# Hybrid mLSTM and pooling block on eight cores: q weights without the split, and the x buffers released as they are consumed

## The chip, the cores and the metric

The kernel runs on the 8 cores of one Trainium2 chip, every core with the same program. Core c computes the 64 tokens that end at token 64(c+1) and reads all weights itself; nothing is exchanged. The metric is the device time of one execution, that of the slowest core. An execution's time is a little longer than the span of its slowest core, from the first to the last instruction.

## The reference, cut to what matters

All data are float32; the block has 512 tokens of width 2048.

```python
xn = rms_norm(h, g_mix_pre)
proj = xn @ w_in                       # 2048 x (q 1024, k 1024, v 1024, o 1024, gates 16, u 1024)
q, k, v, o, gi, gf, u = split(proj)
q, k = split(silu(causal_depthwise_conv(concat(q, k), w_qk_conv)))   # 4 taps along the tokens
cell = mlstm_chunkwise(q, k, v, log_i, log_f)                        # 8 heads x 128
h_ml = sigmoid(o) * rms_norm(cell, g_mlstm)
h_pool = multiscale_pool(u, w_pool, pool_scale)    # trailing means over 2, 4, 8, 16 tokens
h = h + rms_norm(concat(h_ml, h_pool) @ w_out, g_mix_post)
h = h + rms_norm(square(relu(rms_norm(h) @ w_ff1)) @ w_ff2, g_ff_post)
h = h + rms_norm((p @ w_ple_proj) * sigmoid(rms_norm(h) @ w_ple_gate), g_ple_post)
```

The q of a core's 64 tokens needs the projection of these 64 and of the 3 tokens before them, for the convolution. The k and the gates are needed for all tokens up to the core's last one.

## The kernel before, in words

**The stream.** All weights come as 414 units of 128 x 1024 floats (512 KB), in the order of UNIT_ORDER (lines 73 to 96). A unit has a name and a number: (k0,3) is the fourth unit of the first half of the k weights. Lines 56 to 59 (OWN_BANK, K0_OWN, OWN_STEPS) say which psB bank each of the core's own products has, and which units of o, q and u follow each k unit. After the k units come the rest of u1, the pooling weights, outp (the pooled half of w_out), then eight steps of a token unit x, two v units and one outp unit; then outh, ple, the two feed-forward matrices in turns, and the gate.

**Buffers.** 52 buffers in kinds (SLOTS, line 102): nine "raw" that are there from the start, and others that take the place of tensors no longer needed: "e" (in kf), "l", seven "x" (where the normalised tokens xx lay, which k and q units read), "h", "b", "o", "g", "k", "n", "p", "y", "m", and six "w" (where the split buffers lay). FREE_AT (line 125) has the unit at which each comes free; for "x" it is XX_END, after q1's last unit. ring() gives each unit a buffer beforehand. SyncE issues all loads in the order of the units (lines 365 to 408); before each it waits until the buffer's previous unit is consumed, so a load that waits holds all behind it. Ahead of unit U_FF+14 it also issues the load of x_own into hT, for which it waits for (outh,3).

**Split units.** k0, k1, q0, q1 and x are multiplied as two parts: ScalarE copies the unit to a high part wh (line 850), VectorE subtracts it to get the low part wl (line 1066), and TensorE makes three matmuls (three(), lines 450 to 453): high by high, high by low, low by high. There are WS = 3 buffers for such pairs. The raw buffer of a split unit is free as soon as its low part is made. Calls of lows(name, j) in the programs of ScalarE and VectorE say when, in their written order, the splits up to three ahead are made; upto(min(j + 1, 5)) does so while the x tiles are coming in (lines 873 and 1101).

**Own units.** The o units are multiplied unsplit: two fp32 matmuls a unit, the 64 own tokens as the stationary operand, in two halves of the columns of the array (wide_unit, line 588). A q unit before: six matmuls a unit with 128 tokens as the stationary operand, which hold the 64 tokens and the 3 before them. After the last unit ScalarE copies the bank to ts (own_copy, line 896) and TensorE turns it (own_turn, line 544): q by four transposes, the others by matmuls with comb, which also add the two halves. For q, VectorE makes the convolution from the bank (q_rows, line 1237).

**Order around the change.** TensorE's program is written by hand (lines 639 to 710): k0 units with o0 between them from k0,4 on; k1 units with q0, o1, q1 and u0 between them; turns after the unit where they can be done; then u1. Between k0 and k1, TensorE waits until VectorE has scaled k0's banks (k_scale(0)), which comes behind the gates' chain on VectorE (lines 1178 to 1211), which starts from TensorE's matmuls after k0,5 (lines 644 to 649).

Of the kernel before, what the change touches and what calls it, by code (L numbers as in the profile page):

```python
# [108 lines left out]
def split(u):  # L109

    return UNIT_ORDER[u][0] in ("k0", "k1", "q0", "q1", "x")
# [4 lines left out]
XX_END = 1 + max(UNIT["k1", 7], UNIT["q1", 7])  # L116
SHORT = {"e": UNIT["k1", 5], "l": UNIT["outh", 3], "h": UNIT["outh", 3], "o": UNIT["outh", 15], "b": UNIT["ff1", 7]}
X_OWN = U_FF + 14
# [5 lines left out]
        "h": XX_END, "o": UNIT["o1", 7] + 1, "b": XX_END}  # L124
FREE_AT = [W_LAST[(_i - SLOT_AT["w"]) % WS] + 1 if _k == "w" else FREE[_k] for _i, _k in enumerate(SLOT_KIND)]
# [39 lines left out]
def build(nc, stream, gate_t, x_t, x_tok, x_own, params, edge, p_t, out_t):  # L165
    ctx = ExitStack()
    with ctx:
# [22 lines left out]
        comb = sb("comb", [P, T])  # L190
        eps = sb("eps", [P, 1])
# [41 lines left out]
        sb("gap", [P, 512], F32, heads)  # L233
# [21 lines left out]
        with wide:  # L255
# [14 lines left out]
        psum = ky[:, 0, :].rearrange("p (h t) -> p h t", t=T)  # L270
        nsb = scratch[:, 0:1024]
# [14 lines left out]
            pool_f mixp_f o_sig sg_ready xg_ready em_mm gw_in gw_ready gates_mm den_read  # L286
# [11 lines left out]
         pool_f, mixp_f, o_sig, sg_ready, xg_ready, em_mm, gw_in, gw_ready, gates_mm, den_read,  # L298
# [46 lines left out]
        def wait_low(eng, u):  # L345

            eng.wait_ge(low_ready, LOW_COUNT[u])
# [101 lines left out]
        def _(pe):  # L449
# [63 lines left out]
            def own_unit(name, j):  # L513

                u = UNIT[name, j]
                out = psB[:, S * OWN_BANK[name]:S * (OWN_BANK[name] + 1)]
                if j == 0:
                    pe.wait_ge(*{"o0": (xo_ready, 1), "q0": (gate_sb, 1), "o1": (own_read, 1), "q1": (gate_done, 1),
                                 "u0": (own_read, 2), "u1": (own_read, 3)}[name])
                    if name == "u0":  # L520
                        pe.wait_ge(xg_ready, 1)
                if name[0] == "o":
                    wide_unit(u, out, xo[:, :, 0:T], (2 * j, 2 * j + 1), j == 0, j == 7)
                    return
                if name[0] == "u":
                    slot, use, _ = RAW_RING[u]
                    pe.wait_ge(raw_in[slot], 16 * (use + 1))
                    for i in range(2):
                        for k in range(2):
                            mm = pe.matmul(out[T * k:T * (k + 1), 256 * i:256 * (i + 1)],  # L530
                                           xg[:, 2 * int(name[1]) + i, 2 * j + k, :],
                                           raw_of(u)[:, S * k + 256 * i:S * k + 256 * (i + 1)],
                                           start=j == 0 and i == 0, stop=j == 7 and i == 1)
                    mm.then_inc(unit_done, 1)
                    return
                wait_low(pe, u)
                for k in range(2):
                    kt = 2 * j + k
                    w = hi_of(u)[:, S * k:S * (k + 1)], lo_of(u)[:, S * k:S * (k + 1)]
                    first, last = kt == 0, kt == KT - 1  # L540
                    mm = three(out, x_of(kt, 0, P), w, first, last)
                mm.then_inc(unit_done, 1)

            def own_turn(name):

                i = list(OWN_BANK).index(name)
                pe.wait_ge(ts_ready, i + 1)
                out = psB[:, S * OWN_BANK[name]:S * (OWN_BANK[name] + 1)]
                for n in range(NT):
                    src = ts[:, P * n:P * (n + 1)]  # L550
                    if name[0] == "q":
                        mm = pe.transpose(out[:, P * n:P * (n + 1)], src, ident[:, :])
                    else:
                        mm = pe.matmul(out[:, T * n:T * (n + 1)], src, comb[:, :], start=True, stop=True)
                mm.then_inc(own_mm, 1)

            def scores(b, jp):

                if jp == 0:
                    pe.wait_ge(k_done, NT * (b + 1))  # L560
                    pe.wait_ge(q_done, b + 1)
                if b == 0:
                    pe.wait_ge(*((p_f, 1) if jp else (em_ready, 1)))
# [75 lines left out]
            for i in range(8):  # L639
                window_unit("k0", i)  # L640
                if i == 3:
                    gate_columns()
                    stat()
                if i == 5:

                    pe.wait_ge(gate_sb, 1)
                    pe.wait_ge(row_ready, 2)
                    pe.matmul(psB[0:H, S:2 * S], gsel[:, 0, :], gsb[:, :], start=True, stop=True)
                    pe.matmul(psB[0:H, 0:S], gsel[:, 1, :], gsb[:, :], start=True, stop=True).then_inc(gate_f, 1)
                for name, j in K0_OWN.get(i, ()):  # L650
                    own_unit(name, j)

            for i in range(8):
                window_unit("k1", i)
                if i == 0:
                    own_turn("o0")
# [7 lines left out]
                elif i == 1:  # L664

                    pe.wait_ge(dw_arg, 1)
                    for h in range(H):
                        mm = pe.matmul(psB[:, S + T * h:S + T * (h + 1)], nsel[:, h, :], gem[:, :],
                                       start=True, stop=True)
                    mm.then_inc(em_mm, 1)  # L670
                elif i == 4:
                    own_turn("q0")
                elif i == 5:
                    own_turn("o1")
                elif i >= 6:
                    scores(0, i - 6)
# [3 lines left out]
            own_turn("q1")  # L680
# [158 lines left out]
        def _(act):  # L839
# [28 lines left out]
            for j in range(KT // 2):  # L868
# [4 lines left out]
                upto(min(j + 1, 5))  # L873
# [17 lines left out]
            def o_sigmoid(b):  # L891
                act.wait_ge(own_read, 2 * b + 1)
# [3 lines left out]
            def own_copy(name):  # L896
# [8 lines left out]
                src = psB[:, S * OWN_BANK[name]:S * (OWN_BANK[name] + 1)]  # L905
                if name[0] == "q":
                    act.activation(ts[:, :], src, ACT.Copy, scale=tokf[:, 0:1]).then_inc(ts_ready, 1)
                else:
                    act.activation(ts[:, :], src, ACT.Copy).then_inc(ts_ready, 1)
# [15 lines left out]
            lows("k0", 6)  # L925
# [3 lines left out]
            act.activation(gab[:, :], gab[:, :], ACT.Ln, bias=1.0).then_inc(gate_ln, 1)  # L929
            lows("k0", 7)  # L930
            own_copy("o0")
            lows("q0", 0)
            lows("k1", 1)
# [3 lines left out]
            lows("q0", 3)  # L937
# [5 lines left out]
            lows("k1", 2)  # L943
            k_silu(1)
            lows("k1", 3)
            k_silu(2)
            own_copy("q0")
            lows("q1", 0)
            k_silu(3)
            own_copy("o1")  # L950
            lows("k1", 5)
            q_silu(0)
            lows("k1", 6)
            lows("k1", 7)
            own_copy("q1")
# [3 lines left out]
            q_silu(1)  # L959
# [98 lines left out]
        def _(dve):  # L1058
# [19 lines left out]
            dve.wait_ge(consts, 4)  # L1078
            dve.tensor_tensor(comb[:, :], ident[:, 0:T], ident[:, T:P], ALU.add).then_inc(consts, 1)
# [14 lines left out]
            for j in range(KT // 2):  # L1094
# [6 lines left out]
                upto(min(j + 1, 5))  # L1101
# [61 lines left out]
            def o_rows(b):  # L1163
                dst = sg[:, NT * b:NT * (b + 1), :]
                dve.wait_ge(own_mm, 2 * b + 1)
# [45 lines left out]
            k_scale(0)  # L1211
            lows("k1", 0)
# [14 lines left out]
            o_rows(0)  # L1227
            lows("q0", 1)
            k_conv(0)
            lows("k1", 1)  # L1230
            k_conv(1)
            lows("q0", 4)
            lows("k1", 2)
            k_conv(2)
            lows("q0", 6)
            lows("k1", 3)
            def q_rows(b):

                dve.wait_ge(own_mm, 2 * b + 2)
                if b:  # L1240
                    dve.wait_ge(q_done, b)
                y = own_tile(f"q{b}", P)
# [11 lines left out]
                dve.nop().then_inc(own_read, 1)  # L1254
# [31 lines left out]
            lows("k1", 4)  # L1286
            k_conv(3)
            lows("q1", 0)
            q_rows(0)
            lows("k1", 5)  # L1290
            dve.wait_ge(unit_done, UNIT["o1", 7] + 1)
            o_rows(1)
            lows("q1", 3)
            dve.wait_ge(dw_ready, 1)
            lows("k1", 6)
            weigh(0, 0)
# [4 lines left out]
            q_rows(1)  # L1301
# [203 lines left out]
```

## Time and profile before

| | us |
|---|---|
| median of 3 runs (lowest, highest) | 741.68 (740.49, 742.43) |
| profiled execution | 742.36 |
| span of its slowest core, core 4 | 740.6 |
| spans of the eight cores | 731.9 to 740.6 |
| busy in the span: TensorE, VectorE, ScalarE | 637.2, 206.0, 120.8 |
| moved by DMA | 223.38 MB, mean 302 GB/s |

A profile is of one execution. Line numbers with L are those of the kernel before. A matmul in fp32 is two instructions in the profile; in fp32r it is one. "L451", "L452" and "L453" are the three matmuls of a split unit, wherever it is called. The busy times of matmuls overlap, so the cost of a group is read from the start of its first to the start of what follows.

### The profile page before, as it was taken

To read this page: it belongs to the slowest core of one execution; us is meant where nothing else is said; L and a number is where in the kernel's file an instruction comes from. 1 tells how busy PE (TensorE), PEld (TensorE's weight loads), DVE (VectorE), ACT (ScalarE), POOL (GpSimd) and SP (SyncE) were. 2 spreads that over 40 slices of the span, in tenths; PEclk is the share of its full clock that TensorE was granted. 3 is DMA by queue.
4 is the path that set the end of the run, shared out by engine and by line. 5 is a ranking of instruction groups with operands and counts; after the bars stand their busy time and mean duration, and the time that the engine had idled before them with its cause. 6 is when DMAs were issued, how large, how long until landed. Compare 5 with 4: busy or idle time off the path is not lost.

```text
span 740.6 us, 7582 instructions; the slowest of 8 cores (731.9 to 740.6 us)
## 1 busy us (share of the span) xinstructions
PE 637.2 (86%) x3166; PEld 316.7 (43%) x3166; DVE 206.0 (28%) x323; ACT 120.8 (16%) x174; POOL 5.2 (1%) x13
## 2 busy tenths in 40 slices
PE   7999899999899998999987677777777776779985
PEld 6765676777567775533321121121111111115523
DVE  6878784537445211310000000000000000001313
ACT  5722153411341111110000000000000000001201
POOL 0100000000000000000000000000000000000000
PEclk9999899999799999999999999999999999999999
DMA  8975369988999999999999999999999999999992
GB/s 244 332 225 193 115 198 304 280 252 244 334 341 320 340 319 300 336 340 319 336 326 333 339 330 336 328 332 338 330 338 325 334 332 327 336 335 330 332 329 86
DMA packets 64801, 223.38 MB, mean 302 GB/s; under 512 B 9208, under 2 KB 9464, under 8 KB 64768
## 3 DMA queue, kind: packets, MB, share of 16 engines
q1 hardware_dynamic: 64768, 222.91, 91.9%
q8 instruction: 25, 0.41, 0.2%
q14 instruction: 8, 0.07, 0.0%
HBM read 222.36 MB, written 0.52 MB: 301 GB/s over the span
## 4 chain that ended last, share of the span: by engine, by line
DMA 48%; PE 42%; DVE 4%; SPq 3%; issue 1%; ACT 1%; DVEq 0%; ACTq 0%
DMA raw_x<-stream 15%; DMA raw<-stream 10%; PE psB L593 10%; DMA raw_w<-stream 8%; DMA raw_y<-stream 5%; PE psA L451 5%; PE psA L452 5%; PE psA L453 5%; PE psA L593 4%; DMA raw_k<-stream 3%; DMA ky<-stream 3%; DMA raw_g<-stream 3%; DMA xin<-x_t 2%; SPq L390 2%; PE psA L508 2%; PE psB L530 2%
## 5 line engine op out<-in xcount | busy, mean ns | idle before, releaser
L1392 DVE SCALAR_TENSOR_TENSOR qf<-psA,rowp 128x256 f32<-128x256 f32 x16 | 6.8, 425 | 312.3 <-PE psA L608 312.3
L1021 ACT ACTIVATE hs<-psA 128x512 f32<-128x512 f32 x16 | 9.6, 598 | 322.0 <-PE psA L593 322.0
L451 PE MATMUL psA<-xx,wh 128*128 128x512 f32 x128 | 53.0, 414 | 5.9 <-DVE wl L1066 3.3
L453 PE MATMUL psA<-xx,wl 128*128 128x512 f32 x128 | 52.0, 406 | 0.0
L452 PE MATMUL psA<-xx,wh 128*128 128x512 f32 x128 | 52.0, 406 | 0.0
L593 PE MATMUL psB<-raw,qf 128*64 128x512 f32 x116 | 30.6, 614 | 8.1 <-DMA raw<-stream 7.9
L593 PE MATMUL psA<-raw,zf 128*64 128x512 f32 x104 | 27.5, 612 | 9.1 <-DMA raw<-stream 8.9
L451 PEld LDWEIGHTS psA<-xx,wh 128*128 128x128 f32 x128 | 24.9, 195 | 18.2 <-DVE wl L1066 6.7
L593 PE MATMUL psA<-raw_x,zf 128*64 128x512 f32 x96 | 24.8, 608 | 8.8 <-DMA raw_x<-stream 8.8
L850 ACT ACTIVATE wh<-raw 128x1024 fp32r<-128x1024 f32 x22 | 23.1, 1054 | 51.7 <-PE psA L453 45.0
L1066 DVE TENSOR_TENSOR wl<-raw,wh 128x1024 fp32r<-128x1024 f32 x22 | 26.7, 1221 | 9.5 <-ACT wh L850 9.3
L453 PEld LDWEIGHTS psA<-xx,wl 128*128 128x128 f32 x128 | 24.8, 194 | 6.1
L452 PEld LDWEIGHTS psA<-xx,wh 128*128 128x128 f32 x128 | 24.8, 194 | 5.6
L451 PE MATMUL psA<-ph,wh 128*128 128x512 f32 x64 | 26.1, 407 | 0.0
L593 PE MATMUL psB<-raw_w,qf 128*64 128x512 f32 x80 | 21.3, 614 | 5.3 <-DMA raw_w<-stream 5.3
L452 PE MATMUL psA<-pl,wh 128*128 128x512 f32 x64 | 25.4, 396 | 0.0
L453 PE MATMUL psA<-ph,wl 128*128 128x512 f32 x64 | 25.4, 396 | 0.0
L593 PE MATMUL psB<-raw_x,qf 128*64 128x512 f32 x72 | 19.4, 615 | 6.0 <-DMA raw_x<-stream 6.0
L593 PE MATMUL psA<-raw_w,zf 128*64 128x512 f32 x72 | 18.6, 607 | 5.6 <-DMA raw_w<-stream 5.6
L608 PEld LDWEIGHTS psA<-comb,hs 128*128 128x128 f32 x128 | 15.5, 191 | 13.0 <-issue 12.2
L608 PEld LDWEIGHTS psA<-comb,ysb 128*128 128x128 f32 x128 | 15.5, 191 | 12.2 <-issue 9.7
L593 PEld LDWEIGHTS psA<-raw,zf 128*64 128x64 f32 x104 | 5.7, 135 | 30.4 <-DMA raw<-stream 22.5
(287 smaller groups left out, 877.3 us busy)
## 6 DMA issues: line engine op xcount, KB each, us to landing
raw<-stream SPq DMA_DIRECT2D x125, 512.0 KB, 18.6
raw_x<-stream SPq DMA_DIRECT2D x61, 512.0 KB, 19.0
raw_w<-stream SPq DMA_DIRECT2D x42, 512.0 KB, 18.6
raw_k<-stream SPq DMA_DIRECT2D x32, 512.0 KB, 19.1
raw_g<-stream SPq DMA_DIRECT2D x31, 512.0 KB, 18.8
raw_p<-stream SPq DMA_DIRECT2D x28, 512.0 KB, 19.1
raw_n<-stream SPq DMA_DIRECT2D x24, 512.0 KB, 19.1
raw_l<-stream SPq DMA_DIRECT2D x16, 512.0 KB, 8.6
```

The lines of the kernel that those rows point to most:

```text
L390: sp.dma_start(raw_of(u), source).then_inc(raw_in[slot], 16)
L451: pe.matmul(out, a[0], b[0], start=first, stop=False)
L452: pe.matmul(out, a[0], b[1], start=False, stop=False)
L453: return pe.matmul(out, a[1], b[0], start=False, stop=last)
L508: mm = pe.matmul(psA[T * k:T * (k + 1), S * (2 + b) + P * h:S * (2 + b) + P * (h + 1)], yt[:, j % 2, k, a:a + T], raw_of(u)[:, S * k + P * ...
L530: mm = pe.matmul(out[T * k:T * (k + 1), 256 * i:256 * (i + 1)], xg[:, 2 * int(name[1]) + i, 2 * j + k, :], raw_of(u)[:, S * k + 256 * i:S ...
L593: mm = pe.matmul(out[T * k:T * (k + 1), :], x[:, kt, :], raw_of(u)[:, S * k:S * (k + 1)], start=first, stop=last)
L608: mm = pe.matmul(out[:, i, :], src[:, P * i:P * (i + 1)], comb[:, :], start=True, stop=True)
L850: act.activation(hi_of(u), raw_of(u), ACT.Copy).then_inc(hi_ready, 1)
L1021: act.activation(hs[:, c % 2, :], psA[:, S * (c % 2):S * (c % 2 + 1)], ACT.Copy).then_inc(hs_ready, 1)
L1066: dve.tensor_tensor(lo_of(u), raw_of(u), hi_of(u).bitcast(F32), ALU.subtract).then_inc(low_ready, 1)
L1392: link(dve.scalar_tensor_tensor(out=r, in0=hidden_tile(c), scalar=0.0, in1=over_tiles(rowp[:, 1, :], NT), op0=ALU.max, op1=ALU.mult))
```

## The change

- q0 and q1 are no longer split. For each unit, two fp32 matmuls multiply the 64 own tokens as for o. After every second unit, four more fp32 matmuls (the halo) multiply 16 tokens ahead of the own ones, of which three are used, by four weight tiles, at output partitions 0, 32, 64 and 96 of a second bank (HALO_BANK). Both units' buffers are free only then.
- The turn of q is four matmuls with comb and four with the new sel (3 columns), from ts and a new tile ts2. The row factor is now applied to q by one product on VectorE (into qx), not by the copy.
- The seven x buffers are free one after the other: after k1,0 (two), k1,1 (two), k1,2 (two) and k1,3.
- Order: o0 is spread 3, 3, 2 over k0,4 to k0,6; its turn is ahead of k1,0. Then o1 follows k1,0 and k1,1, q0 follows k1,2 and k1,3, q1 follows k1,4 and k1,5, and u0 follows k1,6 and k1,7, four units each. Only k units are now in the ring of the three split buffers.
- While the x tiles come in, the splits are made at other steps (upto, in ScalarE's and in VectorE's program). x_own is loaded ahead of unit U_FF+26.

```diff
-OWN_BANK = {"o0": 3, "q0": 2, "o1": 3, "q1": 0, "u0": 2, "u1": 3, "p0": 2, "p1": 3}
-SCORE_BANK = 1
-K0_OWN = {_i: [("o0", 2 * _i - 8), ("o0", 2 * _i - 7)] for _i in range(4, 8)}
-OWN_STEPS = {"q0": (0, (3, 2, 2, 1)), "o1": (1, (2, 2, 2, 2)), "q1": (4, (2, 2, 2, 2)), "u0": (5, (3, 3, 2))}
+OWN_BANK = {"o0": 3, "o1": 3, "q0": 2, "q1": 1, "u0": 0, "u1": 3, "p0": 0, "p1": 3}
+HALO_BANK = {"q0": 0, "q1": 3}
+SCORE_BANK = 2
+K0_OWN = {4: [("o0", 0), ("o0", 1), ("o0", 2)], 5: [("o0", 3), ("o0", 4), ("o0", 5)], 6: [("o0", 6), ("o0", 7)]}
+OWN_STEPS = {"o1": (0, (4, 4)), "q0": (2, (4, 4)), "q1": (4, (4, 4)), "u0": (6, (4, 4))}
...
-    return UNIT_ORDER[u][0] in ("k0", "k1", "q0", "q1", "x")
+    return UNIT_ORDER[u][0] in ("k0", "k1", "x")
...
-X_OWN = U_FF + 14
+X_OWN = U_FF + 26
...
-FREE_AT = [W_LAST[(_i - SLOT_AT["w"]) % WS] + 1 if _k == "w" else FREE[_k] for _i, _k in enumerate(SLOT_KIND)]
+FREE_AT = [W_LAST[(_i - SLOT_AT["w"]) % WS] + 1 if _k == "w" else
+           UNIT["k1", (_i - SLOT_AT["x"]) // 2] + 1 if _k == "x" else FREE[_k] for _i, _k in enumerate(SLOT_KIND)]
...
-                wait_low(pe, u)
+                slot, use, _ = RAW_RING[u]
+                pe.wait_ge(raw_in[slot], 16 * (use + 1))
                 for k in range(2):
...
-                    mm = three(out, x_of(kt, 0, P), w, first, last)
-                mm.then_inc(unit_done, 1)
+                    pe.matmul(out[T * k:T * (k + 1), :], xo[:, 2 * j + k, 0:T], raw_of(u)[:, S * k:S * (k + 1)],
+                              start=j == 0, stop=j == 7)
+                if j % 2:
+                    halo = psB[:, S * HALO_BANK[name]:S * (HALO_BANK[name] + 1)]
+                    for i in range(4):
+                        mm = pe.matmul(halo[32 * i:32 * i + 16, :], xo[:, 2 * j - 2 + i, T:NO],
+                                       raw_of(u - 1 + i // 2)[:, S * (i % 2):S * (i % 2 + 1)],
+                                       start=j == 1, stop=j == 7)
+                    mm.then_inc(unit_done, 2)
...
-                        mm = pe.transpose(out[:, P * n:P * (n + 1)], src, ident[:, :])
+                        pe.matmul(out[:, P * n:P * n + T], src, comb[:, :], start=True, stop=True)
+                        mm = pe.matmul(out[:, P * n + T:P * n + T + CONV - 1], ts2[:, P * n:P * (n + 1)], sel[:, :],
+                                       start=True, stop=True)
...
-                upto(min(j + 1, 5))
+                upto((1, 2, 2, 3, 3, 4, 4, 5)[j])
...
-                    act.activation(ts[:, :], src, ACT.Copy, scale=tokf[:, 0:1]).then_inc(ts_ready, 1)
+                    act.activation(ts2[:, :], psB[:, S * HALO_BANK[name]:S * (HALO_BANK[name] + 1)],
+                                   ACT.Copy).then_inc(ts2_ready, 1)
...
-                y = own_tile(f"q{b}", P)
+                y, n = qx, T + CONV - 1
+                dve.tensor_tensor(qx, own_tile(f"q{b}", P)[:, :, 0:n], row[:, 0:n].unsqueeze(1).broadcast_to([P, NT, n]),
+                                  ALU.mult).then_inc(own_read, 1)
```

In TensorE's, ScalarE's and VectorE's programs the turns, copies, o_rows, q_rows, k_conv and lows calls are put in the new order; o_rows(0) comes just behind k_scale(0), and q_rows(1) ahead of weigh(0, 0).

## Rows read from the trace of the kernel before

**Rows 1.** Cores: span, and mean granted clock of TensorE.
```profile
core 4: 740.6 us, clock 0.984
core 5: 739.7 us, clock 0.988
```
**Rows 2.** Windows of core 4: stretch, its length, busy (instructions) by engine, clock, DMA, GB/s.
```profile
77.50:170.50 93.00, 92.25 (x445) 68.70 (x445) 51.83 (x72) 29.38 (x31) 0.00 (x0) 0.96 0.76 234
170.50:175.00 4.50, 4.50 (x28) 3.17 (x29) 4.18 (x7) 0.69 (x1) 0.00 (x0) 1.00 0.32 83
175.00:352.00 177.00, 172.93 (x1072) 105.49 (x1070) 57.05 (x92) 36.12 (x60) 0.00 (x0) 0.97 0.99 326
352.00:724.00 372.00, 289.21 (x1260) 85.50 (x1258) 25.73 (x52) 17.23 (x33) 0.00 (x0) 1.00 1.00 332
```
**Rows 3.** Loads into the x buffers, 172 to 175.2 us: issue ns, first and last start.
```profile
L390 SPq DMA_DIRECT2D raw_x<-stream x2: 328/379/430, 173.5 to 174.9; - x2
DMA to landing us min/median/max: 3.5/5.9/8.3
```
**Rows 4.** The first loads into the p buffers, core 4.
```profile
L390 SPq DMA_DIRECT2D raw_p<-stream x4: 328/593/652, 270.6 to 272.3; - x4
DMA to landing us min/median/max: 10.4/12.0/12.9
```
**Rows 5.** The same, core 5.
```profile
L390 SPq DMA_DIRECT2D raw_p<-stream x4: 328/502/780, 266.5 to 268.2; - x4
DMA to landing us min/median/max: 14.2/15.6/16.9
```
**Rows 6.** Timeline of TensorE: turn of q0, two o1 units, two q1 units, k1,5.
```profile
132.46 0.60 PE L552 MATMUL psB<-ident,ts 128*128 128x128 f32 x4
132.99 1.94 PE L593 MATMUL psB<-raw,xo 128*64 128x512 f32 x8
134.86 0.50 PE L451 MATMUL psB<-wh,xx 128*128 128x512 f32 x1
...
137.76 0.39 PE L451 MATMUL psA<-xx,wh 128*128 128x512 f32 x1
```
**Rows 7.** Timeline of TensorE: end of k0,3, gate columns, row sums, k0,4.
```profile
36.26 0.40 PE L453 MATMUL psA<-xx,wl 128*128 128x512 f32 x1
36.59 3.64 PE L635 MATMUL psB<-xin,ts 128*32 128x512 f32 x32
40.58 1.12 PE L622 MATMUL psB<-ky,ones 128*128 128x512 f32 x2 [0.35 <-DVE ky L1110]
41.54 0.95 PE L624 MATMUL psB<-ones,ky 128*128 128x2 f32 x8
42.35 0.48 PE L451 MATMUL psA<-xx,wh 128*128 128x512 f32 x1
```
**Rows 8.** Timeline of TensorE: the turn of u1, core 4 and core 5.
```profile
185.78 1.10 PE L554 MATMUL psB<-comb,ts 128*128 128x64 f32 x8 [0.70 <-ACT ts L909]
...
186.13 1.10 PE L554 MATMUL psB<-comb,ts 128*128 128x64 f32 x8 [0.70 <-ACT ts L909]
```
**Rows 9.** Groups of the page: the copies and subtractions of the split.
```profile
L850 ACT ACTIVATE wh<-raw 128x1024 fp32r<-128x1024 f32 x22 | 23.1, 1054 | 51.7 <-PE psA L453 45.0
L1066 DVE TENSOR_TENSOR wl<-raw,wh 128x1024 fp32r<-128x1024 f32 x22 | 26.7, 1221 | 9.5 <-ACT wh L850 9.3
```
**Rows 10.** Waits of TensorE, 42 to 180 us: in total, times, longest.
```profile
PE psA L451 <- DVE scratch L1118: 2.6, 1, 2.6
PE psB L451 <- DVE wl L1066: 0.7, 1, 0.7
```
**Rows 11.** Windows, 187 to 198 us, core 4 and core 5.
```profile
187.00:198.00 11.00, 9.67 (x34) 5.39 (x34) 5.09 (x10) 4.19 (x9) 0.00 (x0) 0.53 1.00 334
...
187.00:198.00 11.00, 9.55 (x71) 6.95 (x71) 6.25 (x12) 5.13 (x11) 0.00 (x0) 1.00 1.00 333
```

More of the change, by code:

```diff
@@ L190, in build @@
         comb = sb("comb", [P, T])
+        sel = sb("sel", [P, CONV - 1])
         eps = sb("eps", [P, 1])
@@ L232, in build @@
         pp = sb("pp", [P, H, T], F32, heads)
-        sb("gap", [P, 512], F32, heads)
+        ts2 = sb("ts2", [P, S], F32, heads)
         emx = sb("emx", [P, H, T], F32, heads)
@@ L517, in own_unit @@
                 if j == 0:
-                    pe.wait_ge(*{"o0": (xo_ready, 1), "q0": (gate_sb, 1), "o1": (own_read, 1), "q1": (gate_done, 1),
-                                 "u0": (own_read, 2), "u1": (own_read, 3)}[name])
+                    pe.wait_ge(*{"o0": (xo_ready, 1), "o1": (own_read, 1), "q0": (gate_done, 1), "q1": (own_read, 2),
+                                 "u0": (ts2_ready, 1), "u1": (ts2_ready, 2)}[name])
+                    if name == "q1":
+                        pe.wait_ge(em_ready, 1)
                     if name == "u0":
@@ L548, in own_turn @@
                 out = psB[:, S * OWN_BANK[name]:S * (OWN_BANK[name] + 1)]
+                if name[0] == "q":
+                    pe.wait_ge(ts2_ready, int(name[1]) + 1)
                 for n in range(NT):
@@ L562, in scores @@
                 if b == 0:
-                    pe.wait_ge(*((p_f, 1) if jp else (em_ready, 1)))
+                    pe.wait_ge(*((p_f, 1) if jp else (own_read, 3)))
                     bank = psB[:, S * SCORE_BANK:S * (SCORE_BANK + 1)]
@@ L651, in _ @@
                     own_unit(name, j)
+            own_turn("o0")
             for i in range(8):
@@ L670, in _ @@
                     mm.then_inc(em_mm, 1)
+                elif i == 2:
+                    own_turn("o1")
                 elif i == 4:
                     own_turn("q0")
-                elif i == 5:
-                    own_turn("o1")
-                elif i >= 6:
+                elif i == 6:
+                    own_turn("q1")
+                if i >= 6:
                     scores(0, i - 6)
@@ L905, in own_copy @@
                 src = psB[:, S * OWN_BANK[name]:S * (OWN_BANK[name] + 1)]
+                act.activation(ts[:, :], src, ACT.Copy).then_inc(ts_ready, 1)
                 if name[0] == "q":
-                    act.activation(ts[:, :], src, ACT.Copy, scale=tokf[:, 0:1]).then_inc(ts_ready, 1)
-                else:
-                    act.activation(ts[:, :], src, ACT.Copy).then_inc(ts_ready, 1)
+                    act.activation(ts2[:, :], psB[:, S * HALO_BANK[name]:S * (HALO_BANK[name] + 1)],
+                                   ACT.Copy).then_inc(ts2_ready, 1)
             def pooled_copy(b):
@@ L929, in _ @@
             act.activation(gab[:, :], gab[:, :], ACT.Ln, bias=1.0).then_inc(gate_ln, 1)
+            own_copy("o0")
             lows("k0", 7)
-            own_copy("o0")
-            lows("q0", 0)
-            lows("k1", 1)
+            lows("k1", 0)
             act.wait_ge(dw_arg, 2)
@@ L936, in _ @@
             act.activation(dws, dws, ACT.Exp).then_inc(dw_ready, 1)
-            lows("q0", 3)
+            lows("k1", 1)
             act.wait_ge(em_mm, 1)
@@ L943, in _ @@
             lows("k1", 2)
+            own_copy("o1")
             k_silu(1)
@@ L946, in _ @@
             k_silu(2)
+            k_silu(3)
             own_copy("q0")
-            lows("q1", 0)
-            k_silu(3)
-            own_copy("o1")
+            lows("k1", 4)
+            q_silu(0)
             lows("k1", 5)
-            q_silu(0)
+            own_copy("q1")
             lows("k1", 6)
+            q_silu(1)
             lows("k1", 7)
-            own_copy("q1")
             own_copy("u0")
@@ L958, in _ @@
             pooled_copy(0)
-            q_silu(1)
             k_silu(5)
@@ L1078, in _ @@
             dve.wait_ge(consts, 4)
+            link(dve.tensor_tensor(sel[:, :], ident[:, 0:CONV - 1], ident[:, 32:32 + CONV - 1], ALU.add))
+            for i in (2, 3):
+                link(dve.tensor_tensor(sel[:, :], sel[:, :], ident[:, 32 * i:32 * i + CONV - 1], ALU.add))
             dve.tensor_tensor(comb[:, :], ident[:, 0:T], ident[:, T:P], ALU.add).then_inc(consts, 1)
@@ L1211, in _ @@
             k_scale(0)
+            o_rows(0)
             lows("k1", 0)
@@ L1284, in o_gain @@
                 dve.tensor_tensor(dst, dst, gains(C_MLSTM, NT * b, NT * (b + 1)), ALU.mult).then_inc(sg_ready, 1)
-            lows("k1", 4)
-            k_conv(3)
-            lows("q1", 0)
             q_rows(0)
             lows("k1", 5)
-            dve.wait_ge(unit_done, UNIT["o1", 7] + 1)
-            o_rows(1)
-            lows("q1", 3)
             dve.wait_ge(dw_ready, 1)
             lows("k1", 6)
+            q_rows(1)
             weigh(0, 0)
@@ L1300, in _ @@
             k_conv(4)
-            q_rows(1)
             k_conv(5)
```

35 lines of the change are left out of this document (15 added, 20 removed).

## The prediction

> **What bounds the kernel now.** I read the cores first: the slowest, core 4, spans 740.6 us, core 5 is 0.9 us below it [rows 1]. The profiled execution took 742.36 us, 1.76 us more than that span and 0.68 us more than the median of the three runs, 741.68; the sums below are made on spans and carried over with +1.76 − 0.68 = +1.1 us.
>
> Then the stages of core 4 [rows 2]. From 352 to 724 us the DMA engines are busy all the time (share 1.00, 332 GB/s) and TensorE for 289 of 372 us: there the weight stream is the bound, one 512 KB unit every 524,288 B / 332 GB/s = 1.58 us. From 175 to 352 us both are full: DMA 0.99, TensorE 173 of 177. Before that TensorE alone is full (92.25 of 93 us from 77.5 to 170.5) and the DMA engines are not: from there to 175 us they stand idle for 0.24 × 93 + 0.68 × 4.5 = 25 us. The bytes do not change, so the end moves by as much of this idle time as is removed, and by nothing else, as long as TensorE stays ahead of the stream in the last stage.
>
> Why do they idle? The queue waits for buffers. At 173.5 us, just after the last q1 unit, the first raw_x load is issued and lands 3.5 us later: the queue was empty [rows 3]. At that moment the seven x buffers and the h and b buffers all come free. From there the queue fills up, and the next place where buffers are short is the four p buffers, which wait for the last token unit (x,7). On core 4 they are issued at 270.6 us and the first lands 10.4 us later [rows 4]; on core 5 at 266.5 and 14.2 us [rows 5]. With an empty queue it would be about 3.5 us [rows 3]. So the stream can be only 10.4 − 3.5 = 6.9 us (core 4) or 10.7 us (core 5) earlier before x,7 holds it up. Every us that TensorE reaches x,7 later comes off that.
>
> **What the change gives the stream.** The x buffers are released pairwise after k1,0, k1,1, k1,2 and one after k1,3, instead of all after q1: some 90, 75, 65 and 50 us earlier. Seven units of 1.58 us are 11 us of transfers that can be done in idle time. I followed the ring of buffers unit by unit with the durations below; by the first v units the stream is about 11 to 12 us ahead. The q units hold their raw buffers longer than before (till TensorE has read them in pairs, not till they are split), and four o1 units now stand between two k units; both are in that count. Then the p buffers cap the lead. So x,7 decides.
>
> **What it costs TensorE up to x,7.** Term by term:
> - q units. Before, one unit is 6 matmuls of 128x512; two units take 137.76 − 134.86 = 2.90 us [rows 6]. After, a unit is two fp32 matmuls of 64 columns like the o units, two of which take 134.86 − 132.99 = 1.87 us [rows 6], and each pair adds four halo matmuls of 16 columns in four column groups. The nearest row is the gate columns: 32 instructions in four groups of 32 take 3.64 us, 0.91 us for four matmuls (two instructions each) [rows 7]. So a pair is 1.87 + 0.91 = 2.78 against 2.90: −0.12 × 8 = −1.0 us. The work is not less: "unsplit" saves TensorE nothing.
> - Changes of shape. From the last k0,3 matmul at 36.26 to the first gate column there are 0.33 us [rows 7], where the pitch within a shape is 2.90 / 12 = 0.24 [rows 6]: 0.10 us each, rounded up. Two more per pair, 16 in all: +1.6 us (between 0 and 1.6).
> - The turns of q. Four transposes took 132.99 − 132.46 = 0.53 us [rows 6]. Now four matmuls of 64 columns, 8 instructions that take 1.10 us to the end of the last [rows 8], so about 0.93 until the next can start, and four of 3 columns, like the ones of 2 columns: 8 instructions in 42.35 − 41.54 = 0.81 [rows 7]. 1.74 − 0.53 = +1.2, twice: +2.4 us.
> - The x stage. The fifth split (k0,4) moves from j=4 to j=7, so between the landing of the last x tile and the row sums ScalarE has one more copy of 1.05 us and VectorE one more subtraction of 1.22 us [rows 9]. In core 4 TensorE waits for these sums at 40.58 already (0.35 us) [rows 7]. k0,3 also gets its split later. Bounds 0 (TensorE has queued work) and 2.3 (both in full); I take +1.1, since the two engines work in a pipe and only the longer counts.
> - The gate chain starts one o0 unit (0.93 us) later (three instead of two after k0,4), and k1,0 waits for the end of this chain on VectorE (2.6 us) [rows 10]: +0.9. In return the turn of o0 (0.93, as above) now lies in that wait: −0.9. The wait itself stays, about 2.6 us.
> - The wait of q0 for its split, 0.7 us [rows 10], goes: −0.7.
> - Off the path: 16 copies of 1.05 us on ScalarE and 16 subtractions of 1.22 us on VectorE [rows 9]. They were hidden already: ScalarE is busy 29 and VectorE 52 of 93 us there [rows 2]. The extra copies of the halo (two), the q_rows product (two) and the four-step build of sel are under 1 us each and hidden under k units of 5.7 us.
> - The load of x_own moves 12 units back, 12 × 1.58 = 19 us. Should it come late for the first residual sum, TensorE waits there, with the stream full behind it [rows 2]: no cost up to some us.
> Sum: −1.0 + 1.6 + 2.4 + 1.1 + 0.9 − 0.9 − 0.7 = +3.4 us. Bounds: 0.7 (no shape cost, x stage hidden) to 5.
>
> A rule of the Trainium skill speaks against the halo term. "TensorE: Matmul & The Clock Gate", Part 3: Packing small matmuls, gives 2.38× for three matmuls packed in column groups, not 3×; by that a packed group costs 1.26 of a single one, 1.21 us against the single 0.96 [rows 7], 0.3 us more than my 0.91, and the sum would be 2.4 us larger. The gate columns here show 3.64 us for four groups of four, so this trace does not agree and I stay with it.
>
> **The result of the sum.** Gain = (latency of the first p load) − 3.5 − 3.4. Core 5: 14.2 − 6.9 = 7.3, to 732.4 us. Core 4: 10.4 − 6.9 = 3.5, to 737.1. But core 4 reached x,7 late for a reason of its own: between 187 and 198 us its TensorE had a granted clock of 0.53 (mostly the 1.2 GHz level), core 5 had 1.00 (2.4 GHz) [rows 11], after short waits for the copies of ts on both. The turn of u1 starts at 185.78 and 186.13 us [rows 8]; from there core 4 needs 84.8 us to x,7 [rows 4], core 5 80.4 [rows 5]: the fall costs 4.4 us. Before, this cost nothing, since the DMA lead covered it; afterwards it counts in full. Without it core 4 ends at 740.6 − 7.9 = 732.7.
> Forecast: the slowest core spans 732.7, so 733.8 us; I say 734.0.
>
> **Rivals.**
> - A, the clock falls again on a slow core: 737.1 + 1.1 = 738.2 us. For it: the waits that precede it stay, and core 4 showed it. Against: core 5, with the same waits, did not. Part of the "faster" cases.
> - B, slower: the halo matmuls do not run beside each other, since 16 columns are not the 32 of the gate columns. Place: the eight halo groups. Price: four single ones at 0.96 [rows 7] are 3.84 instead of 0.91, 8 × 2.93 = +23.4 us; x,7 on core 4 comes 26.8 us later against 6.9 of room: 740.6 + 19.9 = 760.5, time about 761. It decides from 6.9 − 3.4 = 3.5 us more than my sum, 1.35 us a group. For it: no row has 16 columns; against: the column group is set by where the output starts, and that is the same.
> - C, slower: TensorE waits in the k1 stage for splits. With three split buffers, k1,2 is split only after ScalarE's exp of the decay weights, and each k unit's buffer is refilled in the queue's order, behind loads that wait for others. Laid out with k units of 24 × 0.24 = 5.7 us, own units of 0.93 and splits of 1.05 + 1.22 us [rows 6, 9], each split comes out at least 5 us ahead of its use. If five k units waited 2.5 us each, x,7 would be 15.9 us later against 11.3 of room: 4.6 us slower, about 746.
> - D, x,7 is not what holds the stream, and the full lead of 11 us is kept: 740.6 − 11 + 1.1 = 730.7. Possible if TensorE is later by nothing (the mean clock is 0.96 from 77.5 to 170.5 [rows 2], so 0.04 × 93 = 3.7 us of it could come back).
> - E, no change: the idle time is only moved behind x,7 because TensorE is 7 us later. 741.7.
>
> **Numbers.** Forecast case (731 to 736) 0.48; A (736 to 739.4) 0.18; D 0.09; E and partial losses 0.08; B 0.06; C and other slower cases 0.11. A measurement tells 0.3%, 2.2 us, from no change. Faster 0.77, same 0.07, slower 0.16. The range that holds 8 in 10 reaches from D to small losses of C: 729.5 to 743; the likeliest case's own is 731 to 736.
>
> **What would show it.** In the profile after: the landing of the first raw_p load about 3.5 us after issue (the stream held by x,7), and x,7 done 3 to 4 us later than before on cores with equal clocks; no buffer wait that empties the queue between 115 and 165 us; DMA share above 0.9 from 115 us on; halo groups at 0.9 us; a turn of q at 1.7 us; TensorE's wait before k1,0 still near 2.6 us. If the p loads land more than 6 us after issue, the cap was elsewhere; if TensorE waits for VectorE or DMA in the k1 stage by more than 3 us in all, C holds; if the DMA engines idle as much as before ahead of 175 us, the account is wrong at its root.

## The result, and the profile after

The changed kernel takes 734.09 us (median of 4 runs, 733.48 to 734.75); the kernel before took 742.05 us beside it. The ratio is 0.989, 95% interval 0.9862 to 0.9919: 8 us less, between 6 and 10. The forecast was 734.0. The profiled execution took 733.85 us. Some executions of any of these programs, the one before included, run several per cent longer; the ratios here and below leave them out, the medians do not. That the number was met is partly luck: two terms were missed in opposite directions, and the traces and runs below show which.

The cores of the changed kernel:

```profile
core 4: 729.3 us, clock 0.987
core 5: 726.1 us, clock 0.995
core 7: 732.1 us, clock 0.986
```

Core 7 is now the slowest; before, its span was 738.7 us. Core 5 gained 13.6 us and core 4 11.3 against [rows 1], core 7 only 6.6; over all eight cores it is from nothing (core 3) to 13.6 us, 7.8 on average. Such differences of one core also hold how early it began in either execution: from one to the other the first gate column of core 3 came 2.9 us later, that of core 1 4.1 us earlier. Windows (columns as in [rows 2]) of the changed kernel, the first five of core 7, the last of core 5:

```profile
77.50:170.50 93.00, 93.00 (x482) 57.04 (x481) 35.32 (x71) 15.61 (x20) 0.00 (x0) 0.97 0.79 252
170.50:175.00 4.50, 4.50 (x43) 3.35 (x44) 4.43 (x8) 0.00 (x0) 0.00 (x0) 1.00 0.90 255
175.00:352.00 177.00, 172.34 (x1090) 104.32 (x1088) 54.34 (x78) 35.59 (x59) 0.00 (x0) 1.00 0.98 325
...
262.00:266.00 4.00, 4.00 (x30) 3.14 (x30) 0.75 (x1) 0.69 (x1) 0.00 (x0) 1.00 0.45 165
262.00:282.00 20.00, 18.11 (x152) 13.16 (x152) 3.52 (x5) 3.23 (x5) 0.00 (x0) 1.00 0.86 262
...
77.50:170.50 93.00, 93.00 (x504) 57.98 (x504) 36.92 (x73) 15.72 (x20) 0.00 (x0) 0.99 0.79 261
```

The same two windows of core 7 before, and its loads into the p buffers:

```profile
77.50:170.50 93.00, 92.23 (x442) 68.43 (x441) 50.38 (x71) 29.60 (x31) 0.00 (x0) 0.95 0.75 224
...
262.00:282.00 20.00, 18.10 (x151) 13.05 (x151) 3.52 (x5) 3.24 (x5) 0.00 (x0) 1.00 1.01 319
...
L390 SPq DMA_DIRECT2D raw_p<-stream x4: 328/580/767, 265.0 to 266.9; - x4
DMA to landing us min/median/max: 14.1/15.5/16.9
```

The idle time ahead of 175 us shrank: core 7 moved 224 GB/s in its first window before and 252 now, core 4 had 0.76 and 234 [rows 2]. From 115 to 175 us its DMA share is now 0.98 (0.95 on the lowest core), above the 0.9 that the forecast gave as a sign; what idle time is left lies ahead of 110 us. A new, short idle time stands at 262 to 266 us. It is the wait of the p buffers for x,7. Loads into them, core 5 and core 7 of the changed kernel:

```profile
L394 SPq DMA_DIRECT2D raw_p<-stream x4: 328/428/430, 262.2 to 263.5; - x4
DMA to landing us min/median/max: 3.3/5.6/7.6
...
L394 SPq DMA_DIRECT2D raw_p<-stream x4: 328/429/692, 265.2 to 266.5; - x4
DMA to landing us min/median/max: 4.1/7.6/9.5
```

Where core 5 had 14.2 us from issue to landing of the first load [rows 5], it has 3.3: the queue is empty when x,7 ends, as forecast.

TensorE of core 7 in the k1 stage of the changed kernel (start, duration in us, engine, line; L545 is the main part of a q unit, L551 its halo group, L566 and L567 the turn of q0):

```profile
120.51 0.40 PE L457 MATMUL psA<-xx,wl 128*128 128x512 f32 x1
120.83 1.94 PE L545 MATMUL psB<-kf,xo 128*64 128x512 f32 x8
122.70 1.05 PE L551 MATMUL psB<-kf,xo 128*16 128x512 f32 x8
123.68 1.94 PE L545 MATMUL psB<-raw,xo 128*64 128x512 f32 x8
...
132.23 0.33 PE L566 MATMUL psB<-comb,ts 128*128 128x64 f32 x2
132.40 0.34 PE L567 MATMUL psB<-sel,ts 128*128 128x3 f32 x2
132.60 0.41 PE L566 MATMUL psB<-comb,ts 128*128 128x64 f32 x2
...
134.01 1.94 PE L545 MATMUL psB<-raw_x,xo 128*64 128x512 f32 x8
```

A pair of q units takes 123.68 − 120.83 = 2.85 us, its halo group 123.68 − 122.70 = 0.98 with the change of shape in it, and the turn of q0 134.01 − 132.23 = 1.78. Between 42 and 180 us core 7's TensorE waits for one thing only (in total, times, longest):

```profile
PE psA L455 <- DVE scratch L1137: 2.8, 1, 2.8
```

### The profile page after: what moved, and what is told of

It is laid out like the page before. It is cut to its first block, busy times and chain, and to the rows that moved or that the text cites. A ratio compares the mean times of both kernels' runs of the same rounds, so it can differ in the third digit from the quotient of the medians.

```text
span 732.1 us, 7652 instructions; the slowest of 8 cores (726.1 to 732.1 us)
## 1 busy us (share of the span) xinstructions
PE 634.0 (87%) x3222; PEld 306.3 (42%) x3222; DVE 188.7 (26%) x312; ACT 104.7 (14%) x160; POOL 5.9 (1%) x13
## 4 chain that ended last, share of the span: by engine, by line
DMA 49%; PE 42%; DVE 4%; SPq 2%; issue 1%; ACT 1%; DVEq 0%; ACTq 0%
DMA raw_x<-stream 13%; DMA raw<-stream 10%; PE psB L609 10%; DMA raw_g<-stream 5%; PE psA L455 5%; DMA raw_w<-stream 5%; PE psA L456 5%; PE psA L457 5%; PE psA L609 4%; DMA raw_y<-stream 3%; DMA scratch<-stream 3%; DMA raw_p<-stream 3%; DMA raw_k<-stream 3%; DMA pin<-p_t 2%; DMA xin<-x_t 2%; PE psA L512 2%
## 5 line engine op out<-in xcount | busy, mean ns | idle before, releaser
L609 PE MATMUL psB<-raw_x,qf 128*64 128x512 f32 x88 | 24.5, 641 | 7.6 <-DMA raw_x<-stream 7.6
L609 PE MATMUL psA<-raw_w,zf 128*64 128x512 f32 x96 | 24.8, 608 | 5.4 <-DMA raw_w<-stream 5.2
L609 PE MATMUL psA<-raw_x,zf 128*64 128x512 f32 x80 | 21.1, 610 | 7.6 <-DMA raw_x<-stream 7.6
L609 PE MATMUL psA<-raw_p,zf 128*64 128x512 f32 x56 | 15.5, 645 | 7.3 <-DMA raw_p<-stream 7.3
L624 PEld LDWEIGHTS psA<-comb,hs 128*128 128x128 f32 x128 | 15.8, 194 | 14.1 <-issue 13.3
L609 PE MATMUL psB<-raw_g,qf 128*64 128x512 f32 x64 | 16.9, 611 | 5.2 <-DMA raw_g<-stream 5.2
L1082 DVE TENSOR_TENSOR wl<-raw,wh 128x1024 fp32r<-128x1024 f32 x15 | 18.3, 1223 | 10.0 <-ACT wh L867 9.7
L624 PEld LDWEIGHTS psA<-comb,ysb 128*128 128x128 f32 x128 | 15.5, 191 | 12.2 <-issue 9.7
L867 ACT ACTIVATE wh<-raw 128x1024 fp32r<-128x1024 f32 x15 | 15.8, 1051 | 24.0 <-DMA raw<-stream 19.1
## 6 DMA issues: line engine op xcount, KB each, us to landing
raw_x<-stream SPq DMA_DIRECT2D x72, 512.0 KB, 18.9
```

Source lines behind the costliest of these rows:

```text
L609: mm = pe.matmul(out[T * k:T * (k + 1), :], x[:, kt, :], raw_of(u)[:, S * k:S * (k + 1)], start=first, stop=last)
L624: mm = pe.matmul(out[:, i, :], src[:, P * i:P * (i + 1)], comb[:, :], start=True, stop=True)
L867: act.activation(hi_of(u), raw_of(u), ACT.Copy).then_inc(hi_ready, 1)
L1082: dve.tensor_tensor(lo_of(u), raw_of(u), hi_of(u).bitcast(F32), ALU.subtract).then_inc(low_ready, 1)
```

## Experiments

The ratios are to the kernel before, run beside each (medians 742.05 to 743.02); where median and ratio differ, the ratio is used. A change is one or two parts in a hundred here, and an interval is about 1.5 us wide to either side. "Gain" is (1 − ratio) × 742.

| kernel | median us | ratio (95% interval) | gain us |
|---|---|---|---|
| changed kernel | 734.1 | 0.989 (0.9862 to 0.9919) | 8.2 |
| late_x | 744.4 | 1.0023 (1.0002 to 1.0044) | −1.7 |
| split_q_step_x | 740.9 | 0.9973 (0.9956 to 0.9991) | 2.0 |
| own_only | 742.4 | 0.9995 (0.9982 to 1.0008) | 0.4 |
| release_own | 733.7 | 0.987 (0.985 to 0.9891) | 9.6 |
| own_back | 740.1 | 0.9956 (0.9938 to 0.9975) | 3.3 |
| delay_after | 740.9 | 0.997 (0.9955 to 0.9985) | 2.2 |
| delay_before | 747.4 | 1.0049 (1.003 to 1.0068) | −3.6 |
| x_stage_back | 734.1 | 0.9883 (0.9863 to 0.9903) | 8.7 |
| halo_last | 730.6 | 0.9828 (0.9804 to 0.9853) | 12.8 |
| rows_later | 730.3 | 0.983 (0.9806 to 0.9855) | 12.6 |
| release_own_rows | 730.3 | 0.9823 (0.9802 to 0.9843) | 13.1 |

**late_x: the changed kernel without the early release.**

```diff
-           UNIT["k1", (_i - SLOT_AT["x"]) // 2] + 1 if _k == "x" else FREE[_k] for _i, _k in enumerate(SLOT_KIND)]
+           UNIT["u0", 7] + 1 if _k == "x" else FREE[_k] for _i, _k in enumerate(SLOT_KIND)]
```

> The changed kernel, but all seven x buffers come free only after the last own unit of the k1 stage (u0,7), the moment at which they came free before the change; q units stay unsplit. Theory (the gain is DMA idle time taken out by the early release): the first x load is issued at about 172 us with an empty queue and lands 3 to 4 us later, the DMA engines idle some 25 us up to there, the first p load lands 10 us or more after its issue, and the time is 740 to 743, nearly that of before. Rival (the gain comes from the q units being unsplit, from less work on ScalarE, VectorE and TensorE): the time stays at 733 to 736.

The whole gain is gone, and 1.7 us more, which is a little above the range expected. The unsplit q units alone bring nothing. Core 2, the slowest of late_x:

```profile
77.50:170.50 93.00, 91.23 (x468) 55.30 (x469) 36.28 (x72) 15.61 (x20) 0.00 (x0) 0.96 0.62 201
```

The DMA engines are busy for 0.62 of the stage, less than the 0.76 before [rows 2]. That may be because the q units, read in pairs and not split early, keep their raw buffers longer; no run tells it apart. Another detail of the expectation missed: the queue is not empty when the x loads start (on core 5 from 175.6 us, with 8.8 us or more to landing).

**split_q_step_x: the early release alone, in the kernel before.**

```diff
-FREE_AT = [W_LAST[(_i - SLOT_AT["w"]) % WS] + 1 if _k == "w" else FREE[_k] for _i, _k in enumerate(SLOT_KIND)]
+FREE_AT = [W_LAST[(_i - SLOT_AT["w"]) % WS] + 1 if _k == "w" else
+           max(UNIT["k1", (_i - SLOT_AT["x"]) // 2], UNIT["q1", (_i - SLOT_AT["x"]) // 2]) + 1 if _k == "x" else
+           FREE[_k] for _i, _k in enumerate(SLOT_KIND)]
```

> The kernel before, q units still split, with one edit: x buffer i comes free after the k1 and the q1 unit that read its part of x last (q1,0 to q1,3, all in the middle of the k1 stage), some 25 to 40 us earlier than before. Theory: this alone carries the gain. x,7 ends where it did (263 to 268 us), the first p load lands about 3.5 us after issue, and each core gains its old latency less 3.5, that is 7 to 11 us: 731 to 735. Rival (the release needs the unsplit q units, or the unsplit itself is the gain): 739 to 742.

Only 2.0 us (between 0.7 and 3.3; one more execution of the same kernel, on another chip, took 739.4 us). The time lies in the rival's range, but not for the rival's reason: release_own below shows that the release needs no unsplit q, and yet it does not pay by itself. Nor did the first p loads land 3.5 us after issue, but 5.7 to 9.4 us on the eight cores. The waits of the DMA queue show why. Core 5, 262 to 300 us, in turn the kernel before, split_q_step_x and the changed kernel (L406, L408 and L410 issue x_own):

```profile
SPq L406 <- PE psB L593: 11.4, 1, 11.4
...
SPq L408 <- PE psB L595: 14.1, 1, 14.1
...
SPq L410 <- PE psB L609: 0.6, 1, 0.6
```

x_own must wait for outh,3, since the h buffer lies where it lands. In the kernel before it stands ahead of ff1,14, so the queue issued nothing for 11.4 us, with everything behind it. On core 4 of the same trace the wait is 12.2 us. It stood there to be read before the prediction, which reckons only with x_own coming late. On core 5 of the kernel before, ff1,14 is issued at 284.9 us and lands 9.3 us later:

```profile
L390 SPq DMA_DIRECT2D raw_k<-stream x2: 452/462/472, 284.9 to 286.1; - x2
DMA to landing us min/median/max: 9.3/10.4/11.6
```

So the room there was about 9.3 − 3.5 = 6 us on a core that had 10.7 at x,7 [rows 5]: a second hold, tighter than the first. It is so on every core: ff1,14 lands 6.2 to 11.7 us after its issue, on each of them at least 2 us less than the first p load (10.4 to 14.5).

**own_back: the changed kernel with x_own where it was.**

```diff
-X_OWN = U_FF + 26
+X_OWN = U_FF + 14
```

> The changed kernel with the load of x_own (and of the p input behind it) put back 14 units into the ff1 and ff2 stream instead of 26. Theory formed from the runs so far: there is a second place that holds the stream. x_own waits for outh,3, and the units behind it wait with it; in the kernel before, ff1,14 is issued only at 285 us, 13 us after the unit ahead of it, and lands 9.3 us later. With the stream 10 us earlier that place decides: ff1,14 is issued at 279 to 283 us with an empty queue and lands 5 to 7 us later than in the changed kernel, and the time is 739 to 741. Rival (what I forecast of this edit: the move costs and brings nothing): 733.5 to 735.

740.1 us, 4.9 us of the gain lost by the ratios: the theory of the second hold stands. Core 5 of own_back, the queue's wait for x_own and the issue of ff1,14, which lands 6.8 us later, at 291.2 us, where the changed kernel has it at 279.5:

```profile
SPq L410 <- PE psB L609: 12.5, 1, 12.5
...
L394 SPq DMA_DIRECT2D raw_k<-stream x2: 428/445/462, 284.4 to 284.9; - x2
DMA to landing us min/median/max: 6.8/7.5/8.3
```

**own_only and release_own: that edit alone, and both together, in the kernel before.**

```diff
-X_OWN = U_FF + 14
+X_OWN = U_FF + 26
```

with it, in release_own, the diff of split_q_step_x.

> The kernel before with x_own moved from 14 to 26 units and nothing else. Theory: its stream is 9 to 10 us late at that place anyway (ff1,14 lands 9.3 us after its issue, with other transfers still under way), so taking the hold away brings 0 to 1 us: 741 to 743. Rival (x_own alone was the gain): 735 to 738.

> The kernel before with q units split as before and two edits: x buffer i comes free after the k1 and the q1 unit that read its part of x last, and x_own moves from 14 to 26 units into the ff1 and ff2 stream. Theory with two holds (x,7 for the p buffers, outh,3 for x_own): these two edits alone carry the gain. x,7 ends at 264 to 268 us, ff1,14 is no longer issued 13 us after the unit ahead of it, and the time is 732 to 736. Rival (the unsplit q units bring some of it by themselves): 738 to 741, as with the early release alone.

2.0 us for the release, 0.4 for the move, 9.6 for both. That is the core of the case: each of two holds hides most of what the other costs. And release_own, with all of q still split, does as well as the changed kernel (0.987 and 0.989, intervals that overlap). No part of the gain is seen to belong to the unsplit q units, which only made it possible to free the x buffers some units earlier still. On core 5 of release_own there is no dip behind x,7:

```profile
262.00:282.00 20.00, 18.11 (x152) 13.35 (x152) 3.51 (x5) 3.24 (x5) 0.00 (x0) 1.00 1.00 330
```

**delay_after and delay_before: TensorE held up ahead of x,0.**

```diff
+            pe.wait_ge(pl_ready, 2 * TT)
+            keep_warm(24, psA[:, 0:P])
             for i in range(8):
                 token_unit(i)
```

> The changed kernel with 24 more 128x128 matmuls on TensorE just ahead of the first token unit (x,0), 5 to 6 us of work that nothing else needs. Theory (x,7 holds the stream): x,7 ends 5 to 6 us later and the time grows by nearly as much, to 739 to 740; the latency of the first p load stays near 3 to 4 us. Rival (x,7 is not what holds the stream): the time stays within 1.5 us of 734.

> The kernel before with the same 24 matmuls in the same place. Theory: its stream has 7 to 11 us of room at x,7, so 5 to 6 us cost nothing: 741 to 743, with the latency of the first p load down from 10 to 14 us to 5 to 9. Rival (TensorE's own time is the bound there, and any delay of it shows at the end): 747.

The added work takes 208.11 − 202.73 = 5.4 us. Core 5 of delay_after, timeline, window and p loads (L631 is the added work):

```profile
202.73 5.62 PE L631 MATMUL psA<-ones 128*128 128x128 f32 x48
208.11 0.48 PE L456 MATMUL psA<-ph,wh 128*128 128x512 f32 x1
...
262.00:282.00 20.00, 19.97 (x175) 15.41 (x175) 2.40 (x4) 1.88 (x3) 0.00 (x0) 1.00 0.53 189
...
L395 SPq DMA_DIRECT2D raw_p<-stream x4: 328/429/1002, 271.7 to 273.0; - x4
DMA to landing us min/median/max: 5.3/7.0/8.6
```

In the changed kernel it costs (0.997 − 0.989) × 742 = 5.9 us, one for one within the intervals: x,7 does hold the stream there, and rival D falls. In the kernel before I expected it free and it cost 3.6. The p loads had the room (5.4 to 9.8 us to landing, now), the second hold had less: on core 4 of delay_before x_own waits 12.9 us, and ff1,14 lands 6.6 us after its issue, on the eight cores 4.4 to 7.0 us. That this hold took all of the 3.6 us is likely and not shown; no run has the delay and x_own moved.

```profile
SPq L407 <- PE psB L594: 12.9, 1, 12.9
...
L391 SPq DMA_DIRECT2D raw_k<-stream x1: 465/465/465, 288.2 to 288.2; - x1
DMA to landing us min/median/max: 6.6/6.6/6.6
```

**x_stage_back: the splits of the x stage in their old order.**

```diff
-                upto((1, 2, 2, 3, 3, 4, 4, 5)[j])
+                upto(min(j + 1, 5))
```

(the same on ScalarE and VectorE)

> The changed kernel with the splits of the x stage in their old order (one weight unit after each pair of x tiles, the fifth at j=4 instead of j=7). My forecast charged this edit 1.1 us of TensorE: by that x,7 ends 1.1 us earlier and the time is 733.0. Theory by the traces of before and after, where TensorE needs the same time from the gate columns to the row sums: 733.5 to 734.7, no change.

734.1 us and 0.9883 against 0.989: no difference, though the intervals are too wide to tell 1.1 us. From the first gate column to the row sums TensorE takes 3.6 us on most cores in either order (3.6 to 4.9 over all cores of both), so in that stretch the 1.1 us that I charged are not there. The wait for the first gate column differs between the cores by more than that, and does not settle it for what lies ahead.

**halo_last: most of the halo left out.** The four matmuls are issued only for j = 7, and the units 1, 3 and 5 count up on their main part.

```diff
-                if j % 2:
+                if j in (1, 3, 5):
+                    mm.then_inc(unit_done, 2)
+                if j == 7:
```

> The changed kernel with the four halo matmuls of a pair only in the last pair of q0 and of q1: six of eight groups are left out, so q is not the reference's in the columns of the window. Theory: a group costs TensorE 0.9 to 1.0 us, x,7 ends 5.5 to 6 us earlier, the stream follows by 3 to 6 us: 728 to 731. Rival (the halo groups lie beside other work or the stream has no lead left): 733 to 734.

730.6 us, 4.6 us more gain. From the row sums to x,7 TensorE takes 219.4 to 221.0 us instead of 224.6 to 226.3, on average 5.9 us less; six groups of 0.98 make 5.9. The stream followed by less: on core 0 the first p load lands 8.2 us after its issue again, and on no core under 5.4 us, so x,7 holds the stream less or no longer. The rest of the 5.9 us would then be limited by the stream's own lead; no run takes that apart.

```profile
L394 SPq DMA_DIRECT2D raw_p<-stream x4: 327/475/686, 260.0 to 261.6; - x4
DMA to landing us min/median/max: 8.2/10.2/11.4
```

**rows_later and release_own_rows: one window sum later.** On VectorE, the third window sum moves behind the reading of k0's product, in the changed kernel and in release_own.

```diff
-            window_rows(2)
             lows("k0", 7)
...
             k_scale(0)
...
             lows("k1", 0)
+            window_rows(2)
             window_rows(3)
```

> The changed kernel with one edit on VectorE: the third of the four window sums (3.9 us) moves from ahead of the scan of gm to behind the reading of k0's product. Theory: the wait of TensorE before k1,0 (2.8 us) goes or falls under 0.5, x,7 ends 2.3 to 2.8 us earlier, and the time falls by nearly as much, to 731 to 732. Rival (the stream cannot use it, since its own lead over x,7 is gone): 733.5 to 734.5.

> As release_own (split q units, early release, x_own at 26), with the third window sum moved behind the reading of k0's product as in rows_later. Theory: the 2.6 us that TensorE waits before k1,0 go, x,7 ends 2.5 us earlier than in release_own, and the time is 729 to 733, as good as the changed kernel with the same edit (730.3). Rival (with split q units VectorE is too full there, and the splits of k1 come late): no better than release_own.

Both take 730.3 us, 12.6 and 13.1 us below the kernel before, and 4 us below the changed kernel. In rows_later the wait is gone, but x,7 came 4.8 us earlier after the row sums on average, not 2.8 (220.3 or 222.0 us where there were 224.6 or 225.8 to 226.3). The rest is the clock: after the wait it was granted at 0.79, without the wait at 1.00. Core 7, the end of the wait in the changed kernel, then 76 to 84 us in the changed kernel and in rows_later:

```profile
76.63 0.48 PE L455 MATMUL psA<-xx,wh 128*128 128x512 f32 x1 [2.80 <-DVE scratch L1137]
...
76.00:84.00 8.00, 7.37 (x25) 5.62 (x25) 6.21 (x8) 0.00 (x0) 0.00 (x0) 0.79 0.02 7
...
76.00:84.00 8.00, 8.00 (x46) 6.50 (x47) 7.86 (x9) 0.00 (x0) 0.00 (x0) 1.00 0.17 52
```

0.21 × 8 = 1.7 us of full clock lost: between the levels of 1.2 and 2.4 GHz (shares 0.5 and 1), some 40% of the stretch stood at the lower one. From 70 to 110 us the eight cores were granted 0.91 to 0.96 in the changed kernel (mean 0.92) and 0.96 to 1.00 in rows_later (mean 0.985), which makes 2.5 us of 40. Five cores of rows_later show no fall there at all, and every core of the changed kernel at least one, within 1.3 us of the end of its wait.

release_own_rows pays for the edit at another place: its wait before k1,0 is gone, but the next one, for the low part of the first q0 unit, is 1.2 to 2.7 us where it was 0.7 to 1.0. x,7 comes 3.6 us earlier after the row sums than in release_own, on average.

## Why the prediction was right, and where it was not

- **Stream-bound, and the gain is idle time removed by the early release:** right. late_x shows it: without the release the gain is −1.7 us.
- **The lead of 11 to 12 us:** right on average. On core 7 the 81st unit of the stream lands at 185.9 us instead of 196.0, on core 4 11.8 us earlier; over the eight cores it is 3.9 to 18.9 us, on average 10.6, and 11.6 at the last unit ahead of the p loads.
- **x,7 caps it:** right for the changed kernel (first p load 3.1 to 5.4 us to landing on all cores, delay_after one for one). It is not a law of this kernel: release_own reaches the same time with the DMA engines at 1.00 behind x,7 and 5.2 to 7.5 us to the first landing, so there its own lead is at least part of the limit.
- **The move of x_own costs nothing:** this step failed, though its price of zero was right. I asked only whether x_own comes late, and not what stands behind it in the queue. The move takes away a hold worth 4.9 us (own_back); had the change not contained it, my sum would have given the same 734 and the time would have been 740.
- **TensorE, +3.4 us to x,7:** too much, and my sign for it, x,7 done 3 to 4 us later, did not appear. x,7 ended 0.2 us later on core 7 and 4.3 us earlier on core 5 (262.2 against 266.5), whose row sums came 1.8 us earlier. Term by term: q pairs, forecast 2.78 plus two shape changes, 2.98, measured 2.85; against 2.90 [rows 6] that is −0.4 us for eight pairs, where I had +0.6. The single durations already held one change of shape each, and I added it again. Turns of q: 1.78 against my 1.74, right. x stage: none seen, not 1.1. Gate chain: the row sums and the gate product lie 16.1 us apart on core 7, where there were 15.2; +0.9, right. The wait before k1,0: 2.8, right. The split wait of q0 is gone, right. Together these give 2.3 − 1.0 = +1.3 us from the row sums to x,7. Core 7 took 226.3 us for that, 0.8 less than before (it began 1.0 later and ended 0.2 later). Of the 2.1 us between, the clock gave back 1.7: from 76 to 104 us it was granted 0.88 where it had been 0.82, 0.06 × 28 us. Taking each core's stretch from the row sums to x,7 times its granted clock gives 221.5 to 222.3 us before and 222.4 to 222.9 after, on average 0.8 more: that is what the edits cost at full clock. I had named the clock's return only as rival D, and the forecast counts none of it for the k1 stage. Why it fell less often was not tried.
- **What a hold costs:** "latency less 3.5" was too little. Core 7 issues its p loads 0.2 us later than before and sees them land 9.8 us earlier, but ends only 6.6 us earlier. From 262 to 282 us it moved 262 GB/s, before 319; (319 − 262) × 20 us is 1.1 MB, at 332 GB/s 3.4 us, and its lead, 9.8 us at the first p load, is 6.4 us four units later. The average over the eight cores says it better than one core: a lead of 11.6 us ahead of the p loads, 9.9 at the first, 7.9 four units later, 7.8 at the last unit of the stream. So some 2 us are lost just behind the first landing, while the queue fills again, and nothing on balance after that. The single cores scatter: core 7 has 8.3 us again at the 201st unit and loses the rest behind the 301st, at over 540 us, where the trace gives no cause. The four cores whose first p load landed within 3.4 us are no better: core 5 loses 1.5 us (load and end, 15.1 and 13.6 us earlier), core 2 4.8 us.
- **How 734.0 came about:** on core 7 the true terms would have been 738.7 − (14.1 − 3.5) + 0.2 = 728.3; 0.6 us of latency and the 3.2 us lost after it bring it to 732.1. The sum charged TensorE 3.2 us too much and the hold, with what follows it, some 3.8 too little; that the two nearly cancel is luck.
- **Rival B:** out. A halo group of 16 columns takes 0.98 us, the change of shape included, near the 0.91 of the gate columns and far from the 3.84 of four single ones. The 2.38× of the Trainium skill, "TensorE: Matmul & The Clock Gate", Part 3: Packing small matmuls, is a figure for three matmuls of 32 columns; my estimate of 1.21 us carried it over to four fp32 ones, and this trace does not agree with that estimate.
- **Rival A**, the long clock fall of core 4 at 187 to 198 us [rows 11]: none of the eight cores shows it in the profiled execution after. Core 2 of late_x has 0.65 there. It comes and goes with the execution, and what starts it stays open. **Rival C:** no wait for splits in the k1 stage at all. **Rival E:** no, the time fell by more than its interval.

## What to carry to other kernels

In a stream with one in-order queue, list every instruction that the queue waits at, not only the one that is late today, and work out the room at each: a gain upstream reaches the end only as far as the smallest of them. Two such holds must be taken away together, and each tested alone looks nearly worthless here (2.0 and 0.4 us, 9.6 together). And before TensorE work is rewritten to free a buffer, ask whether the buffer could be freed under the old code at a finer grain.

## What the hardware showed beside

- A wait of 2.8 us of TensorE went with 2.5 us more that its clock took: on core 7 it was followed by 8 us at a mean granted clock of 0.79, and without it x,7 came 4.8 us earlier on average. Removing it for the price of a reordering on VectorE was worth half as much as the whole change.
- An emptied queue is not made good by its first landing: core 7 moved 262 GB/s in the 20 us around it against 319 before, and 336 from 302 to 352 us, once it was full again. Over the eight cores the lead fell by 2 us more in the four units behind that landing.
- The cores start apart: the first gate column stands at 33.6 to 37.6 us over the eight cores of the changed kernel, and which core is early differs from run to run (core 0 at 34.6 us before, 37.6 after). The time is that of the latest, so part of what one core gains from one execution to the other is this, and not the change.
